# Experts of a mixture ranked by token count on the chip, three of them in plain fp32 on the column halves of TensorE, and weight panels stored as contiguous 8 KB rows

**Trace summary.** How to read it: one execution, slowest core, us unless ns; L and a number is a source line. 1 busy time by engine, 2 the same in 40 slices (tenths; PEclk the granted TensorE clock), 3 DMA queues, 4 the chain that set the end, 5 groups by cost and what they waited for, 6 DMA issues and landing times.

```text
span 1735.3 us, 22489 instructions
## 1 busy us (share of the span) xinstructions
PE 1653.0 (95%) x7552; PEld 1363.9 (79%) x7552; DVE 1357.8 (78%) x1506; ACT 1153.6 (66%) x1321; POOL 49.8 (3%) x59
## 2 busy tenths in 40 slices
PE   6869999999999998999999999999999999999986
PEld 6758788877888876888888888888888888888865
DVE  4775445446697865898998998998989989989975
ACT  4465344445576544787877887787777777877864
POOL 0200000000002600000000000000000000000000
PEclk8979999999999987999999999999999999999998
DMA  8314555543645126699999999999999999999961
GB/s 291 112 70 155 172 173 185 182 165 113 218 146 206 49 97 231 240 372 331 356 377 323 373 369 327 369 363 338 369 355 337 375 338 352 371 348 350 374 252 37
DMA packets 230720, 458.15 MB, mean 264 GB/s; under 512 B 9216, under 2 KB 9728, under 8 KB 230528
## 3 DMA queue, kind: packets, MB, share of 16 engines
q1 hardware_dynamic: 228688, 451.33, 72.4%
q0 software_dynamic: 1008, 4.19, 0.7%
q10 hardware_dynamic: 960, 1.82, 0.3%
HBM read 456.26 MB, written 1.05 MB: 264 GB/s over the span
## 4 chain that ended last, share of the span: by engine, by line
PE 89%; DVE 5%; ACT 4%; issue 1%; DMA 1%; DVEq 0%; SPq 0%; ACTq 0%
PE ps L1695 27%; PE ps L1697 27%; PE ps L1696 27%; PE ps L1903 2%; PE ps L2124 1%; DVE wlo L1077 1%; PE ps L1677 1%; DMA raw<-in_e_w_in_dram 1%; PE ps L2142 0%; PE ps L2143 0%; PE ps L2052 0%; DVE aT_lo L1324 0%; DVE cv L1420 0%; ACT aT_hi L777 0%; ACT whi L596 0%
## 5 line engine op out<-in xcount | busy, mean ns | idle before, releaser
L1603 DVE TENSOR_TENSOR wlo<-raw,whi 128x1024 fp32r<-128x1024 f32 x666 | 790.5, 1222 | 87.4 <-ACT whi L983 68.2
L983 ACT ACTIVATE whi<-raw 128x1024 fp32r<-128x1024 f32 x666 | 692.3, 1058 | 134.0 <-PE ps L1697 133.3
L1695 PE MATMUL ps<-whi,xT_hi 128*128 128x512 f32 (+2 forms) x1248 | 493.3, 395 | 10.7 <-DVE xT_lo L1288 2.8
L1696 PE MATMUL ps<-wlo,xT_hi 128*128 128x512 f32 (+2 forms) x1248 | 489.3, 392 | 0.0
L1697 PE MATMUL ps<-whi,xT_lo 128*128 128x512 f32 (+2 forms) x1248 | 489.3, 392 | 0.0
L1077 DVE TENSOR_TENSOR wlo<-raw,whi 128x1024 fp32r<-128x1024 f32 (+2 forms) x192 | 227.5, 1204 | 176.9 <-ACT whi L596 175.9
L596 ACT ACTIVATE whi<-raw 128x1024 fp32r<-128x1024 f32 (+2 forms) x192 | 194.5, 1026 | 205.7 <-PE ps L1697 194.0
L1695 PEld LDWEIGHTS ps<-whi,xT_hi 128*128 128x128 f32 x1248 | 240.8, 193 | 61.0 <-DVE xT_lo L1288 3.0
L1697 PEld LDWEIGHTS ps<-whi,xT_lo 128*128 128x128 f32 x1248 | 240.4, 193 | 49.3
L1696 PEld LDWEIGHTS ps<-wlo,xT_hi 128*128 128x128 f32 x1248 | 240.6, 193 | 46.9
L1695 PE MATMUL ps<-whi,aT_hi 128*128 128x512 f32 x560 | 226.5, 404 | 7.2 <-DVE aT_lo L1324 7.2
(11 more groups left out here) (332 smaller groups left out, 1229.0 us busy)
## 6 DMA issues: line engine op xcount, KB each, us to landing
raw<-in_o_exp_wd_dram SPq DMA_DIRECT2D x112, 1024.0 KB, 7.1
raw<-in_o_exp_wg_dram SPq DMA_DIRECT2D x111, 1024.0 KB, 7.0
raw<-in_o_exp_wu_dram SPq DMA_DIRECT2D x110, 1024.0 KB, 6.9
raw<-in_o_w_in_dram SPq DMA_DIRECT2D x20, 1024.0 KB, 5.2
raw<-in_e_ffn_wg_dram SPq DMA_DIRECT2D x14, 1024.0 KB, 5.0
raw<-in_e_ffn_wu_dram SPq DMA_DIRECT2D x14, 1024.0 KB, 5.0
raw<-in_e_ffn_wd_dram SPq DMA_DIRECT2D x14, 1024.0 KB, 4.9
raw<-in_e_w_in_dram SPq DMA_DIRECT2D x8, 1024.0 KB, 10.6
```

The costliest lines, as they stand in the source:

```text
L983: a.activation(whi[:, q % SPL, :, :], landing(s, e_is_first, i, n)[:, k:k + HK, :], ACT.Copy).then_inc(s.hi_done, 1)
L1603: v.tensor_tensor(wlo[:, q % SPL, :, :], landing(s, peeled, i, i - base)[:, k:k + HK, :], whi[:, q % SPL, :, :], ALU.subtract).then_inc(s. ...
L1695: pe.matmul(out_ap, lh, rh, start=first, stop=False)
L1696: pe.matmul(out_ap, lh, rl, start=False, stop=False)
```

**Starting point.**

- median of 3 runs: 1739.51 us (1739.27 to 1740.48)
- the profiled execution's own time: 1737.1 us
- its span in the profile: 1735.3 us
- TensorE busy with matmuls: 1653.0 us, 95% of the span
- VectorE busy: 1357.8 us, 78%
- ScalarE busy: 1153.6 us, 66%
- mean granted TensorE clock: 0.968
- read from HBM: 456.26 MB, 264 GB/s over the span
- DMA packets: 230720, of which 230528 under 8 KB, 9728 under 2 KB

**Computes.**

```python
def swiglu(h, wg, wu, wd):
    return (jax.nn.silu(h @ wg) * (h @ wu)) @ wd

def moe_swiglu(hn, router, wg, wu, wd):          # hn 1 x 256 x 1024
    logits = jnp.einsum('bsd,de->bse', hn, router, preferred_element_type=F32)
    top_val, top_idx = lax.top_k(logits, TOP_K)                       # TOP_K = 2
    top_w = jax.nn.softmax(top_val, axis=-1)
    gates = jnp.sum(jax.nn.one_hot(top_idx, N_EXPERTS, dtype=F32) * top_w[..., None], axis=-2)
    out = jnp.zeros(hn.shape, F32)
    for e in range(N_EXPERTS):                                        # N_EXPERTS = 8
        out = out + gates[..., e:e + 1] * swiglu(hn, wg[e], wu[e], wd[e]).astype(F32)
    return out.astype(hn.dtype)                   # wg, wu 8 x 1024 x 3584; wd 8 x 3584 x 1024
```

**Change tried.** The host stores each weight panel so that its 8 KB per SBUF partition lie in one piece; before, each was four runs of 2 KB. This holds for all panels of the kernel. On the chip, VectorE ranks the experts by their token counts (expert 0 stays first, because its panels load before the counts are known). The order of the work is rank 0, 1, 5, 2, 6, 3, 7, 4. Ranks 0 to 4 ("large") are computed as before. Ranks 5, 6 and 7, those with the fewest tokens, get 64 slots and are computed in plain fp32 straight from the landed panels, with no `whi` and `wlo`: of two weight blocks one goes to PSUM partitions 0 to 63 and the other to partitions 64 to 127, with 64 stationary columns each. The activations of two chunks are then turned together, and the down product is accumulated by output halves in the same way. The flag for the second pass is set where a large expert has over 128 tokens or a paired one over 64. In the large experts the last turning of activations now comes ahead of the gather for the next expert.

```diff
+LARGE, PAIRED = 5, 3
+SLOTS = P // 2
+PAIRS = (FCH + 1) // 2
+def paired_order():
+
+    groups = []
+    for k in range(PAIRS):
+        for kind in ("g", "u"):
+            for half in range(2):
+                groups.append((kind, k, half))
+        if k >= 1:
+            groups += [("d", 2 * k - 2, None), ("d", 2 * k - 1, None)]
+    return groups + [("d", j, None) for j in range(2 * PAIRS - 2, FCH)]
...
+def paired_panels(group):
+
+    kind, k, half = group
+    if kind == "d":
+        return [("d", k, 0), ("d", k, 1)]
+    return [(kind, j, half) for j in (2 * k, 2 * k + 1) if j < FCH]
...
+        def expert_dram(n, e):
+
+            at = slice(e, e + 1) if isinstance(e, int) else bass.ds(e, 1)
+            return w["experts"][at, n].rearrange("a p (k c) -> (a p) k c", c=WC)
...
-            with sp.Fori(1, NE) as e:
-                for n, panel in enumerate(order):
-                    i = base + n
-                    r = i - len(AHEAD)
-                    sp.wait_ge(hi_done, e * NHALF + ends[i - RAW])
-                    sp.wait_ge(lo_done, e * NHALF + ends[i - RAW])
-                    sp.dma_start(raw[:, r % RAW, :, :], panel_dram(*panel, e=e)).then_inc(raw_in[r % RAW], 16)
+            sp.wait_ge(ids_set, 1)
+            expert_of = [sp.value_load(ids[0:1, r:r + 1], min_val=0, max_val=NE - 1) for r in range(1, NE)]
...
+            def paired(rank, i, b):
+
+                for n, panel in enumerate(PAIR_PANELS):
+                    r = base + n - len(AHEAD)
+                    if n < RAW:
+                        sp.wait_ge(lo_done, b * NHALF + ends[base + NEXP + n - RAW])
+                    else:
+                        sp.wait_ge(pair.used, (i - 1) * NPAIR + FREED[n - RAW])
+                    sp.dma_start(raw[:, r % RAW, :, :], expert_dram(FFN_AT[panel], expert_of[rank - 1])).then_inc(
+                        raw_in[r % RAW], 16)
+
+            large(1, 1, 0)
+            for i in range(1, PAIRED + 1):
+                paired(LARGE - 1 + i, i, i)
+                large(1 + i, 1 + i, i)
...
+            def rank():
+
+                v.wait_ge(counted, 1)
+                step(v.scalar_tensor_tensor(load[:, 1, :], load[:, 0, :], float(NE), order, ALU.mult, ALU.add))
+                step(v.max(ranked[:, :], load[:, 1, :]))
+                v.max_index(ids[:, :], ranked[:, :], load[:, 1, :]).then_inc(ids_set, 1)
...
-                if before_end:
-                    before_end()
-                down(FCH - 2)
-                turn_act(FCH - 1)
-                if before_last:
-                    before_last()
+                if nt == 1:
+                    turn_act(FCH - 1)
+                    before_end()
+                    down(FCH - 2)
+                    before_last()
+                else:
+                    down(FCH - 2)
+                    turn_act(FCH - 1)
                 down(FCH - 1)
...
+            def paired(s, i, pos):
...
+                halves_of = (slice(0, SLOTS), slice(SLOTS, P))
...
+                def up(kind, k):
+                    out = ps[:, 0 if kind == "g" else 1, :]
+                    for half in range(2):
+                        blocks = landed((kind, k, half))
+                        width = WC if len(blocks) == 2 else WC // 2
+                        for ks in range(KS):
+                            for n, rows in enumerate(halves_of):
+                                block = blocks[n][:, ks, :] if len(blocks) == 2 else                                     blocks[0][:, ks, n * width:(n + 1) * width]
+                                ins = pe.matmul(out[rows, 0:width], xT_pair[:, KS * half + ks, :], block,
+                                                start=(half == 0 and ks == 0), stop=(half == 1 and ks == KS - 1))
+                        ins.then_inc(pair.used, 1)
...
+                def down(j):
+                    k = j // 2
+                    pe.wait_ge(pair.aT_sb, count + (k + 1))
+                    blocks = landed(("d", j, None))
+                    for ks in range(KS):
+                        if 2 * k + 1 < FCH:
+                            x = aT_pair[:, k % 2, ks, halves_of[j % 2]]
+                        else:
+                            x = aT_pair[:, k % 2, ks % 2, halves_of[ks // 2]]
+                        for n, rows in enumerate(halves_of):
+                            ins = pe.matmul(ps[rows, 2, :], x, blocks[n][:, ks, :], start=(j == 0 and ks == 0),
+                                            stop=(j == FCH - 1 and ks == KS - 1))
+                    ins.then_inc(pair.used, 1)
...
+                if s is main:
+                    large(s, base, 1, 1, False)
+                    with pe.Fori(1, PAIRED + 1) as i:
+                        paired(s, i, i * 2)
+                        large(s, base, i + 1, i * 2 + 1, False, back=paired_scatter)
...
+def laid_out(a, k, n, col, width):
+
+    return a[..., k * P:(k + n) * P, col:col + width].reshape(*a.shape[:-2], n, P, width).swapaxes(-3, -2)
```

More of the change, by code:

```diff
@@ L211, in __init__ @@
         self.back_ps = sem(name + "_back_ps")
+class PairedSems:
+    def __init__(self, sem):
+        self.used = sem("pair_used")
+        self.silu = sem("pair_silu")
+        self.prod = sem("pair_prod")
+        self.aT_ps = sem("pair_aT_ps")
+        self.aT_sb = sem("pair_aT_sb")
 def build(nc, w, x, p, const, small, out):
@@ L428, in landing, with panel_dram @@
             return raw[:, place_of(s, first_expert, i, n) % RAW]
[L430 to L437, removed]
+        offsets = np.cumsum([0] + [n * P * width for _, _, n, _, width in panels[:starts["experts"]]]).tolist()
+        after = panels[starts["experts"] + NE * NEXP:]
+        offsets += np.cumsum([offsets.pop()] + [n * P * width for _, _, n, _, width in after]).tolist()
+        def panel_dram(i):
+            _, _, n, _, width = panels[i]
+            at = offsets[i if i < starts["experts"] else i - NE * NEXP]
+            return w["panels"][at:at + n * P * width].rearrange("(p k c) -> p k c", p=P, c=width)
+        def expert_dram(n, e):
+            at = slice(e, e + 1) if isinstance(e, int) else bass.ds(e, 1)
+            return w["experts"][at, n].rearrange("a p (k c) -> (a p) k c", c=WC)
         block = ctx.enter_context(nc.Block())
@@ L454, in _ @@
                 load(i, panels[i])
-            order = ffn_panels("o_exp_wg", "o_exp_wu", "o_exp_wd")
             base = starts["experts"]
-            for n, panel in enumerate(order):
+            for n in range(NEXP):
                 i = base + n
@@ L999, in take_tokens_hi, with take_tokens, result_hi, paired_result_hi @@
                              ACT.Copy).then_inc(s.xe_hi, 1)
-            def result_hi(s, used, count):
+            def take_tokens(s, count):
+                a.wait_ge(s.xe_ps, count)
+                a.activation(xT_pair[:, :, :], ps[:, 6:8, :].rearrange("p b (k c) -> p (b k) c", k=4)[:, :, 0:SLOTS],
+                             ACT.Copy).then_inc(s.xe_hi, 1)
+            def result_hi(s, used):
                 a.wait_ge(s.half_used, used)
                 a.activation(y_hi[:, :], ps[:, 2:4, :].rearrange("p b c -> p (b c)"), ACT.Copy).then_inc(s.y_hi, 1)
-            def expert(s, base, e, peeled):
-                first, ahead = expert_splits(s, base, e)
-                shift, count = e * NHALF + first, e * FCH
+            def paired_result_hi(s, i):
+                a.wait_ge(pair.used, i * NPAIR)
+                a.activation(y_hi[:, 0:WC], ps[:, 2, :], ACT.Copy).then_inc(s.y_hi, 1)
+            def large(s, base, b, pos, peeled, pairs_before=None, pairs_after=False):
+                first, ahead = expert_splits(s, base, b, pos, peeled)
+                shift, count = b * NHALF + first, b * FCH
                 ahead(SPL)
@@ L1025, in expert, with paired, gated, turned @@
                 ahead(end(("d", FCH - 3, 1)) + LAG)
-                copy_tokens(s, e + 2)
+                aT_part_hi(s, 1, count, FCH - 1)
+                copy_tokens(s, pos + 2)
                 ahead(end(("d", FCH - 2, 1)) + LAG)
-                aT_part_hi(s, 1, count, FCH - 1)
-                take_tokens_hi(s, e + 2)
+                if pairs_after:
+                    take_tokens(s, pos + 2)
+                else:
+                    take_tokens_hi(s, pos + 2)
                 ahead(NHALF)
+            def paired(i, b, pos):
+                first = ends[starts["experts"] - 1]
+                at, count = (i - 1) * NPAIR, (i - 1) * PAIRS
+                def gated(k):
+                    width = WC if 2 * k + 1 < FCH else WC // 2
+                    a.wait_ge(pair.used, at + (PAIR_AT["g", k, 1] + 1))
+                    if k >= 2:
+                        a.wait_ge(pair.prod, count + (k - 1))
+                    a.activation(sg[:, k % 2, 0, 0:width], ps[:, 0, 0:width], ACT.Silu).then_inc(pair.silu, 1)
+                def turned(k):
+                    n = 4 if 2 * k + 1 < FCH else 2
+                    a.wait_ge(pair.aT_ps, count + (k + 1))
```

(155 more changed lines are left out.)

162 lines of the change are left out of this document (106 added, 56 removed).

**Effect.** The kernel now needs 3.3% less time.

| | before | after |
|---|---|---|
| median | 1739.39 us | 1680.34 us (1680.15 to 1680.76) |
| span of the profiled execution | 1735.3 us | 1678.3 us |
| ratio of the times | | 0.9667, 95% interval 0.9652 to 0.9681 |
| paired expert and the large one behind it | 248.1 us (two experts) | 225.9 to 228.1 us |

What follows compares the result with a forecast made beforehand. TensorE was taken to bound the experts before, panel landing the paired ones. Three paired experts give 75 us; less 4 us per return and 4 for ranking, plus 3 for turning: -62 us. Forecast 1675 us, range 1635 to 1730.

Steps and rivals of the forecast that it cites:

- TensorE sets the time of the experts before: Experts of the kernel before: TensorE, 99.4% busy at full clock, was taken as the limit, about 125 us an expert.
- A pair of matmuls costs 0.853 us if the halves overlap: Paired experts: two 512-column plain fp32 matmuls on both column halves take the time of one, 84 pairs 72 us.
- The way to the other side: Paired experts: without overlap of the halves, about 155 us each and the kernel about 1830 us; slower was given 0.17.
- The panels set the time of a paired expert: Paired experts: panel landing at 400 GB/s, 110 us less about 10 us landed ahead, limits them to about 100 us.
- Ten microseconds off for panels landed ahead, four back at each return to a large expert: Paired experts: about 10 us saved by panels already in the ring; 4 us lost at each return, finding it empty.
- Near 355 GB/s the gain would shrink to 30 us: Paired experts: if halves overlap but DMA stays near 355 GB/s, the kernel gains only some 30 us; no separate chance.
- Four microseconds for the ranking: Ranking of experts by token count on VectorE: claimed to cost the kernel 4 us once.
- Three microseconds from the earlier last turning: Five large experts: turning the last activations earlier was claimed to give about 3 us back.

**Why the prediction was right, and where its terms were off.**

The prediction gave 1675 us, a gain of 64 us; the measured time is 1680.3 us, a gain of 59 us. The prediction's terms add up to 62 us, which is 1677 us; the further 2 us have no term behind them.

**The main cause.** Three of the eight experts run their weights through TensorE in plain fp32 on two column halves at once. In the other five three fp32r matmuls per block take 0.23 us each, about 0.70 us a block; in the paired ones two blocks share 0.86 us, 0.43 us a block. TensorE's own time in such an expert falls from 124 us to 82.3 us (measured with only a quarter of each weight panel loaded), and the landing of the panels then holds it at 102.3 us. With both blocks sent to the same half of the partitions the kernel took 1834.1 us, with the halves as in the change 1680.3 us.

**TensorE sets the time of the experts before.** Right. TensorE was 99.4% busy, and the new layout alone left the kernel at 1737.5 us (ratio 0.9994, 0.9980 to 1.0009), although the DMA engines were then busy for 92.4% of the time instead of 97.0% at the same rate (352 to 354 GB/s).

**A pair of matmuls costs 0.853 us if the halves overlap.** Right: 0.86 us. The Trainium skill (TensorE: Matmul & The Clock Gate, Measured speedup vs the span model) reports 2.38 times for three column tiles. The trace agrees that column tiles run together: 32 records take 7.09 us on two halves and 13.95 us on one, 1.97 times as long.

**The way to the other side.** Right in its mechanism and its size, though it did not come about: without overlap the prediction had 155 us for a paired expert and 1830 us for the kernel; with one half alone they were 154.4 us and 1834.1 us.

**The panels set the time of a paired expert.** Right. With a quarter of each panel loaded the kernel took 1618.4 us and TensorE no longer waited for panels. The rate was put too low, 400 GB/s where 419 was measured, so 42 panels need 105 us and not 110. The Trainium skill (DMA: Bandwidth & Descriptors, Measured (HBM→SBUF, 128 partitions, SWDGE, issued from GpSimd)) has 425 GB/s for a single core that loads 16 MB, issued from GpSimd. The 419 GB/s of this trace, from 1 MB loads issued from SyncE with several under way at once, lie close to it.

**Ten microseconds off for panels landed ahead, four back at each return to a large expert.** Mis-sized, and the error goes against that of the rate. The 105 us of landing became 102.3 us from the first paired matmul to the first large one, and that already holds the wait at the return (1.26 us of idle TensorE there). The net credit was 3 us, where the prediction had 10 - 4 = 6. So a paired expert with its return was put at 104 us (110 - 10 + 4) and took 102.3 us: two errors of 5 and 3 us that in part cancel, by luck.

**Near 355 GB/s the gain would shrink to 30 us.** By the prediction's own terms it would be about 20 us: 124 us of landing, less 10, plus 4 are 118 us, 7 us less than 125 in each of three experts, 21 us together; the 4 us for the ranking and the 3 us of the turning leave 20. The measured case lies elsewhere. With the change but 2 KB runs the DMA moved 387 GB/s, a paired expert took 110.1 us and the kernel 1703.9 us, a gain of 34 us. That the 30 us stand near these 34 is luck. The 353 GB/s of the experts before, with a DMA share of 0.97, were no ceiling but TensorE's demand.

**Four microseconds for the ranking.** Too low. 27 small instructions on VectorE, from 705.8 to 711.2 us, held back the next `wlo`, TensorE stood for 4.0 us, and then its clock was granted at half for part of the next stretch. The wait (total us, times, longest), and two windows around it (length, busy us of TensorE's matmuls, its weight loads, VectorE, ScalarE and GpSimd, granted clock, DMA share, GB/s):

```profile
PE ps L1904 <- DVE wlo L1770: 4.0, 1, 4.0
```

```profile
700.00:712.50 12.50, 8.55 (x39) 6.76 (x37) 11.19 (x34) 7.93 (x9) 0.00 (x0) 1.00 0.63 246
712.50:725.00 12.50, 12.49 (x50) 10.14 (x51) 11.01 (x11) 7.75 (x9) 0.00 (x0) 0.86 0.24 84
```

The mean clock of 0.86 is a mix of 1.2 and 2.4 GHz; the matmuls behind the wait came 0.43 us apart instead of 0.23, nine of them, some 1.8 us. Together 5.8 us by these rows, where the gather of the first expert was 5.7 us later than before (the last turning, 0.4 us, also stands ahead of that gather now, so the agreement is no closer than some tenths).

**Three microseconds from the earlier last turning.** Right, as far as it can be separated. Before, TensorE waited for the turned activations once in each of the eight experts, 0.6 us each; in the changed kernel that wait is gone, which is 3 us in five large experts. The wait in the kernel before:

```profile
PE ps L1695 <- DVE aT_lo L1324: 4.9, 8, 0.6
```

The first large expert behind expert 0 took 123.3 us where one took 124.0 us before.

**A term that the prediction did not have.** In front of the second and third paired expert TensorE stood for 2.0 and 1.7 us, 3.7 us together. Both times it had just gone back to the head of its loop, which now holds a paired and a large expert; the first paired expert, entered without that, has no such gap, and the loop of the kernel before, with one expert in it, shows none. What TensorE did there the profile doesn't show, and no run tells the cause. The three paired experts with their returns gave 65 us (3 x (124.0 - 102.3)) where the terms had 63; these 3.7 us and the dearer ranking took back more than that.

**What to carry to other kernels.**

Where a matmul needs only 64 stationary columns, send two independent ones to the two column halves: the pair costs what one did (0.86 us for 512 moving columns in plain fp32). Plain fp32 on one half alone was too dear here (1834 us); on both halves it beats three fp32r passes on full columns. It also frees the engines that made the splits, but that was worth nothing by itself: they were just as idle in the kernel that took 1834 us.

A DMA share near 1 beside a steady rate doesn't say that the rate is a ceiling; look for a stretch where the consumer is faster (353 GB/s at a share of 0.97 beside 387 GB/s in the same kind of runs here). And a layout change that gives nothing today (1737.5 against 1737.7 us) can be worth 24 us (1703.9 against 1680.3 us) once another change has made the transfers the limit: test it again then. Where a change puts more into a loop, look also at the first instructions behind its turn: here TensorE stood there for 2.0 and 1.7 us, for a reason that no run shows.

**What the runs showed of the hardware.**

- TensorE overlapped the two halves even where four calls to one half stood ahead of four to the other: 32 records took 8.97 us, against 7.09 us alternating and 13.95 us with all on one half (there into the same PSUM addresses). A strict order of starts would have given about 12.4 us, an estimate from the same rows: 29 steps of 0.43 us, one saved at each of three changes of half. The Trainium skill (TensorE: Matmul & The Clock Gate, Part 3: Packing small matmuls — row/col tiling) tells of a reorder window in which weight loads are pulled ahead, and also of matmuls that start in strict program order; the 8.97 us don't fit such a strict order. That matmuls start early is inferred from the durations; the rows don't name the half of a record. Alternating is still 1.9 us better per 32 records, and was worth 18 us to the kernel.
- For the same 1 MB panels into the same buffers, the layout with source runs of 8 KB gave 419 GB/s and that with runs of 2 KB 387 GB/s, each steady over some 60 to 100 us. At the start of the kernel the two were only 3% apart (415 to 426 against 404 to 412 GB/s), so the length of a run is not shown to be the whole of it.
- Waits of TensorE of up to 1.8 us every 5 us in the paired experts left its granted clock at 1.00 over the whole 102.3 us; one wait of 4.0 us was followed by matmuls at half that clock. With 2 KB runs, and waits of up to 2.3 us in the first paired expert, the mean granted clock was 0.98 over its 110.1 us.
